# Merging blocks at the start and behind attention, and turning the attention outputs one unit later, in a hybrid attention and expert block

## The chip, the cores and the metric

The kernel runs on one core of a Trainium2 chip, as one program. The metric is the device time of one execution in microseconds. The engines named below are TensorE (PE, with its weight loads PEld), VectorE (DVE), ScalarE (ACT), GpSimd (POOL) and SyncE (SP, which here only issues transfers); each works through its own list of instructions in order, and they meet only at semaphores. All arithmetic is in 32-bit floats.

## The reference, cut to what matters

One layer, 1024 tokens, model width 1024:

```
mod = silu(c) @ w_ada + b_ada;  sh1, sc1, gt1, sh2, sc2, gt2 = six pieces of 1024
h   = rms_norm(x, g1) * (1 + sc1) + sh1
mix = (latent attention, 8 heads | differential attention, 4 heads)(h @ w_in) @ w_out
x   = x + gt1 * mix
h   = rms_norm(x, g2) * (1 + sc2) + sh2
y   = experts(h): the top 4 of 32 by softmax of h @ w_router; clamped SwiGLU 1024 -> 2048 -> 1024
out = rms_norm(x + gt2 * y, g_final)
```

Attention is chunk-causal: a query reads the keys of its own chunk of 64 and all chunks before it. The differential heads subtract a second softmax, times a learned lambda, from the first.

## The kernel before, in words

Tokens lie in 8 tiles of 128. The program is a sequence of blocks; at the end of a block every engine waits until all have finished their lists. There are five.

**Block one** builds constants, reads the small vectors and computes the first two pieces of `mod`, sh1 and sc1. Their w_ada columns are cut into four pieces `ada[q]` of 1024 x 512 (2 MB). TensorE multiplies each with `scb`, silu(c) spread over 128 columns, so every row of the result is the same; VectorE picks the diagonal (L435) and sums it (L439) into the columns of `mods`. SyncE issues everything here: seven small loads, `ada[0]`, the positions, the lambdas, the expert biases, `ada[1]` to `ada[3]`, the first value of the routing table (`tinit`, written to DRAM), the turned biases (`bias_scr`), the first tile of x, and w_in, w_ukv, w_uq.

**Block two** norms and turns the first x tile (`norm_x` L665, L669, with the power -1/2 taken on GpSimd, L518; `turn_x` L531; `modulate` L611, which needs sh1 and sc1), and then loops over the 8 tiles. A pass computes the projections on TensorE (L544), normalises, rotates, turns, and stores queries to DRAM. Into each pass VectorE fits four columns of 128 of the other four pieces of `mod` (`add_up`, L685, L687), each from its own 512 KB load that SyncE issues when the one before has been added up; a sum over the partitions on TensorE ends them. In VectorE's list a part stands ahead of each of the norms and of the evacuation of v (L718).

**Block three** is attention. Its order is written out by `attention_plan`: query tiles are taken in five supers, (3), (4, 2), (5, 1), (6, 0), (7), each with 12 units, the 4 differential heads first. A unit is S (scores), W (mixing of the two softmaxes, differential heads only), T (turning of the probabilities), PV (product with v). A score waits for the exponential two scores back, as it overwrites its place. The finished tiles of a super are treated as tails, between the units of the next one: oT (turn the outputs, L916), mix0 and mix1 (times w_out), norm, xT (turn), router, rank, slots (places in the table, scattered by GpSimd, L897). oT waits until all 12 units of its super are evacuated (`s_oev`, L1140). The tables `alone`, `first` and `second` say after which unit a tail comes. At the end of the block the experts are ordered by their counts, and VectorE writes the expert of each pass into `prow` (L1221).

**Block four** runs the experts, the fullest first: 17 wide passes, 14 narrow ones and a loop for what is left. GpSimd reads a pass's rows of the table (`rows_of`, L1332), gathers the tokens from `x_hat` (L1336), and scatters with addition into `x_acc` (L1343); SyncE loads six weight pieces of 2 MB a pass (L1295). Before the first pass SyncE issues two pieces, then the biases, and the third waits for the first gather. **Block five** is the final norm: SyncE has reloaded `x_acc` and a broadcast of `g_final`, ScalarE squares, VectorE and GpSimd take the root, VectorE scales, SyncE stores.

## Time and profile before

| | |
|---|---|
| time of the runs shown, us | 2541.8, 2529.36 and 5101.86; median 2541.8 |
| time of the profiled execution, us | 2535.16 |
| its span, us | 2533.5 |
| mean granted clock of TensorE, of full speed | 0.962 |
| busy, TensorE / its weight loads | 2396.3 us (95%) / 1731.1 us (68%) |
| busy, VectorE / ScalarE / GpSimd | 910.7 / 480.5 / 244.7 us |
| stages, from the timeline | ada and joins to 61.6 us, projections to about 409, attention to about 911, experts to about 2495, final norm to the end |

The run of 5101.86 us is an outlier and is not used. An engine is busy while one of its instructions runs; waiting is not busy. The granted clock is 1.00 where TensorE runs at 2.4 GHz and 0.50 where it runs at 1.2 GHz; a value between is a mean of the two over the stretch.

### The profile page before, as it was taken

The page shows a single profiled execution, that of the slowest core. Times are in us where ns is not written, and L with a number is a line of the kernel's source. Part 1 is how long each engine was busy: PE and PEld are TensorE (multiplying, and loading weights), DVE is VectorE, ACT ScalarE, POOL GpSimd, SP SyncE. Part 2 cuts the span into 40 slices and gives each one's busy share as a digit, 9 for nine tenths or more (in the row PEclk, how much of TensorE's full clock was granted, in tenths as well). Part 3 has the DMA queues.
Part 4 walks back from the last instruction along what each step waited for, and adds up shares of the span by engine and source line. Part 5 has one row for each costly group of instructions (what it writes and reads, how often), then busy time and mean ns, then how long its engine had stood idle before and what let it go on. Part 6 is the DMA issues. An engine that isn't in the chain of part 4 may idle for free.

```text
span 2533.5 us, 32581 instructions
## 1 busy us (share of the span) xinstructions
PE 2396.3 (95%) x12248; PEld 1731.1 (68%) x12248; DVE 910.7 (36%) x2461; ACT 480.5 (19%) x1219; POOL 244.7 (10%) x276
## 2 busy tenths in 40 slices
PE   5999997999999959999999999999999999999993
PEld 2555554676666649999999999999954444444441
DVE  2555555665655422222222222222222222222222
ACT  1121212342333211111111111111111111111112
POOL 0000002010110110110011010101010100000001
PEclk9999997899898969999999999999999999999996
DMA  9222224010110067777777778878899999999984
GB/s 343 82 68 87 68 87 143 1 46 34 38 61 22 21 225 268 241 241 255 253 253 261 254 261 285 271 273 288 285 342 350 362 353 351 355 354 351 358 301 149
DMA packets 276420, 547.53 MB, mean 216 GB/s; under 512 B 11518, under 2 KB 45908, under 8 KB 274364
## 3 DMA queue, kind: packets, MB, share of 16 engines
q1 hardware_dynamic: 263180, 508.05, 56.5%
q0 software_dynamic: 13104, 37.64, 6.3%
q8 instruction: 89, 1.46, 0.2%
q14 instruction: 47, 0.39, 0.0%
HBM read 506.48 MB, written 39.17 MB: 215 GB/s over the span
## 4 chain that ended last, share of the span: by engine, by line
PE 62%; DMA 1%; POOL 0%; issue 0%; DVE 0%; SPq 0%; POOLq 0%; DVEq 0%
PE scores L1417 22%; PE scores L1458 16%; PE bank L1435 11%; PE bank L1478 8%; PE scores L1390 2%; PE bank L1401 1%; PE bank L1449 1%; DMA arena<-in_g_final_dram 0%; DMA arena<-x_hat,arena 0%; DMA x_acc<-arena 0%; POOL arena L1672 0%; DVE arena L1694 0%; SPq L1325 0%; POOLq L804 0%; DVEq L1660 0%
## 5 line engine op out<-in xcount | busy, mean ns | idle before, releaser
L1417 PE MATMUL scores<-arena 128*128 128x136 f32 (+10 forms) x4352 | 575.1, 293 | 0.0
L1417 PEld LDWEIGHTS scores<-arena 128*128 128x128 f32 x4352 | 571.7, 196 | 0.0
L1458 PE MATMUL scores<-arena 128*128 128x512 f32 x960 | 420.5, 591 | 0.0
L1458 PEld LDWEIGHTS scores<-arena 128*128 128x128 f32 x960 | 179.1, 189 | 215.9 <-issue 215.9
L1435 PE MATMUL bank<-arena 128*128 128x136 f32 (+10 forms) x2176 | 291.4, 292 | 0.0
L1435 PEld LDWEIGHTS bank<-arena 128*128 128x128 f32 x2176 | 285.1, 189 | 0.0
L1478 PE MATMUL bank<-arena 128*128 128x512 f32 x480 | 213.7, 592 | 0.0
L1633 DVE TENSOR_SCALAR arena<-scores,arena 128x136 f32<-128x136 f32 (+10 forms) x136 | 51.2, 376 | 399.6 <-PE scores L1417 399.6
L544 PE MATMUL scores<-arena 128*128 128x512 f32 (+2 forms) x512 | 185.3, 522 | 3.1 <-ACT arena L611 3.1
L1533 ACT ACTIVATE arena<-arena 128x136 f32<-128x136 f32 (+10 forms) x136 | 45.0, 331 | 584.8 <-DVE arena L1633 584.8
L544 PEld LDWEIGHTS scores<-arena 128*128 128x128 f32 x512 | 97.1, 191 | 85.8 <-issue 57.8
L1478 PEld LDWEIGHTS bank<-arena 128*128 128x128 f32 x480 | 87.6, 190 | 93.6 <-issue 90.0
L1646 DVE TENSOR_SCALAR arena<-bank,arena 128x136 f32<-128x136 f32 (+10 forms) x136 | 59.3, 436 | 249.1 <-PE bank L1435 249.1
L1603 DVE TENSOR_TENSOR arena<-scores,arena 128x512 f32<-128x512 f32 x60 | 41.5, 692 | 298.3 <-PE scores L1458 298.3
L1032 ACT ACTIVATE arena<-scores,arena 128x512 f32<-128x512 f32 (+7 forms) x128 | 93.9, 737 | 231.8 <-DVE arena L1101 231.5
L1343 POOL DMA_INDIRECT x_acc<-arena x49 | 76.8, 1567 | 570.0 <-issue 471.6
L1336 POOL DMA_INDIRECT arena<-x_hat,arena x50 | 48.6, 972 | 855.5 <-PE scores L1390 836.3
L1516 ACT ACTIVATE arena<-scores,arena 128x128 f32<-128x128 f32 (+11 forms) x264 | 101.7, 470 | 127.7 <-PE scores L1390 127.7
L1548 ACT ACTIVATE arena<-arena 128x256 f32<-128x256 f32 x60 | 25.0, 416 | 499.2 <-DVE arena L1605 499.2
L991 PE MATMUL bank<-arena 128*128 128x512 f32 x256 | 114.4, 599 | 2.1 <-DVE arena L1166 1.3
L1101 DVE TENSOR_REDUCE arena<-scores 128x1 f32<-128x512 f32 (+7 forms) x128 | 96.9, 757 | 4.4
L991 PEld LDWEIGHTS bank<-arena 128*128 128x128 f32 x256 | 47.8, 192 | 58.0 <-issue 54.9
(260 smaller groups left out, 2264.1 us busy)
## 6 DMA issues: line engine op xcount, KB each, us to landing
arena<-in_w_gate_up_dram SPq DMA_DIRECT2D x128, 2048.0 KB, 8.7
arena<-in_w_down_dram SPq DMA_DIRECT2D x64, 2048.0 KB, 9.0
arena<-in_w_ada_dram SPq DMA_DIRECT2D x33, 512.0 KB, 3.8
arena<-in_b_gate_up_dram SPq DMA_DIRECT2D x15, 1024.0 KB, 10.0
arena<-in_x_dram SPq DMA_DIRECT2D x17, 512.0 KB, 3.8
arena<-in_w_ada_dram SPq DMA_DIRECT2D x4, 2048.0 KB, 16.2
...
```

What stands on the lines that cost most here:

```text
L544: m = pe.matmul(bank[b][:, 0:n], hT[:, k, :], win[:, k, lo:lo + n], start=(k == 0), stop=(k == KD - 1))
L991: m = pe.matmul(b[:, :], oT[:, k, :], wout[:, k, h * 512:(h + 1) * 512], start=(k == 0), stop=(k == KD - 1))
L1032: m = act.activation(exps_of(n, b0 * P, (b0 + kb) * P), scores_of(n, b0 * P, (b0 + kb) * P), ACT.Exp, bias=nmax[:, c_:c_ + 1], scale=1.0, ...
L1101: m = v.tensor_reduce(nmax[:, c_:c_ + 1], scores_of(n, b0 * P, hi), AX_X, ALU.max, negate=True)
L1343: pool.indirect_dma_start(x_acc, bass.IndirectOffsetOnAxis(ap=idx[0:rows_, at_, b, 0:1], axis=0), y[0:rows_, b, :], None, compute_op=ALU.a ...
L1417: m = pe.matmul(bank[j % 4][:, half * 256:half * 256 + n], w_slot[j // JP][:, k, lo:lo + 255:2], xT[:, k, 0:n], start=(k == 0), stop=(k == ...
L1435: m = pe.matmul(bank[4 + m_ % 2][:, 0:n], w_slot[NJ + m_ // MP][:, k, lo:lo + P], actT[:, k, 0:n], start=(k == 0), stop=(k == KD - 1))
L1458: m = pe.matmul(bank[q][:, :], xT[:, k, 0:P], w_slot[q][:, k, :], start=(k == 0), stop=(k == KD - 1))
L1478: m = pe.matmul(bank[4 + q][:, :], actT[:, k, 0:P], w_slot[NJ + q][:, k, :], start=(k == 0), stop=(k == KD - 1))
L1516: m = act.activation(xT[:, k, 0:n], bank[g][:, kk * CAP:kk * CAP + n], ACT.Identity, bias=sh2[:, k:k + 1], scale=a2[:, k:k + 1])
L1633: v.tensor_scalar(gate_t[:, 0:n], b[:, 0:n], bc[:, 0, j:j + 1], LIMIT, ALU.add, ALU.min).then_inc(s_gate, 1)
L1646: v.tensor_scalar(yT[:, m_, 0:n], bank[4 + m_ % 2][:, 0:n], bc[:, 2, m_:m_ + 1], gt2[:, m_:m_ + 1], ALU.add, ALU.mult).then_inc(s_yev, 1)
```

## The change

Blocks one and two become one, and so do blocks three, four and five, so their joins go.

- In the first block SyncE issues `ada[0]`, the first x tile, the other `ada` pieces, w_in, the first column part, w_ukv, w_uq, and only then the first value of the table and the biases. The sixteen small loads move to ScalarE's list. TensorE multiplies pieces 0 and 2 of w_ada (`ada_rows`); VectorE takes pieces 1 and 3 (`ada_part`: eight instructions of 128x512 each), TensorE sums them over the partitions (`ada_sums`) and VectorE copies them (`ada_take`). The norm of the first tile stands ahead of that in VectorE's list. ScalarE's modulation waits for a new semaphore `s_a1`, and its store of the differential queries waits until the table and the biases, whose places it now overwrites, are written.
- In attention's plan oT, mix0 and mix1 come one unit later; for a tile that is alone in its super all its tails do.
- At the experts SyncE waits for `prow` and GpSimd for its own scatters, the stores and `prow`; the biases and the wait for the first gather come after one weight piece, not two.

The diff, cut to its core; the bodies of blocks four and five move into attention's block with only the lines shown added:

```diff
-    alone = ((0, "oT"), (2, "mix0"), (3, "mix1"), (5, "norm"), (6, "xT"), (7, "router"), (8, "rank"), (10, "slots"))
-    first = ((0, "oT"), (1, "mix0"), (2, "mix1"), (4, "norm"), (5, "xT"), (6, "router"), (7, "rank"), (8, "slots"))
-    second = ((3, "oT"), (4, "mix0"), (5, "mix1"), (7, "norm"), (8, "xT"), (9, "router"), (10, "rank"), (11, "slots"))
+    alone = ((1, "oT"), (3, "mix0"), (4, "mix1"), (6, "norm"), (7, "xT"), (8, "router"), (9, "rank"), (11, "slots"))
+    first = ((1, "oT"), (2, "mix0"), (3, "mix1"), (4, "norm"), (5, "xT"), (6, "router"), (7, "rank"), (8, "slots"))
+    second = ((4, "oT"), (5, "mix0"), (6, "mix1"), (7, "norm"), (8, "xT"), (9, "router"), (10, "rank"), (11, "slots"))
...
+                for q in range(NADA):
+                    sp.dma_start(ada[q], w_ada_v[:, :, q * 512:(q + 1) * 512]).then_inc(s_ada[q], 16)
+                    if q == 0:
+                        sp.dma_start(xt, x2d[0:P, :]).then_inc(s_x, 16)
+                for g, (lo, n) in enumerate(WIN_GROUPS):
+                    sp.dma_start(win[:, :, lo:lo + n], w_in_v[:, :, lo:lo + n]).then_inc(s_win[g], 16)
                 load_part(0)
+                sp.dma_start(wukv, w_ukv[0].rearrange("(k p) n -> p k n", p=P)).then_inc(s_wu, 16)
+                sp.dma_start(wuq, w_uq[0].rearrange("(k p) n -> p k n", p=P)).then_inc(s_wu, 16)
+                sp.wait_ge(s_cst, 7)
+                sp.dma_start(table[0:P * CAP].rearrange("(p j) w -> p j w", p=P), tinit).then_inc(s_end0, 16)
+                sp.dma_start(table[P * CAP:NE * EROWS].rearrange("(p j) w -> p j w", j=CAP),
+                             tinit[0:NE * EROWS // CAP - P]).then_inc(s_end0, 16)
+                sp.wait_ge(s_keep, 1)
+                sp.dma_start(bias_scr, bias_e.rearrange("p a n -> p (a n)")).then_inc(s_end0, 16)
...
+                def ada_rows(q):
+                    pe.wait_ge(s_ada[q], 16)
+                    for k in range(KD):
+                        m = pe.matmul(bank[2 + q // 2][:, :], scb[:, k, :], ada[q][:, k, :], start=(k == 0), stop=(k == KD - 1))
+                    m.then_inc(s_adau, 1)
+
+                def ada_sums(n):
+                    pe.wait_ge(s_accd, n + 1)
+                    for j in range(4):
+                        m = pe.matmul(bank[1][:, 4 * n + j:4 * n + j + 1], accd[:, j * P:(j + 1) * P], ones[:, 0:1],
+                                      start=True, stop=True)
+                    m.then_inc(s_adam, 1)
+
...
+                pe.wait_ge(s_silu, 2)
+                ada_rows(0)
+
+                pe.wait_ge(s_brow, 64)
+                for h in range(2):
+                    pe.transpose(bank[4][:, h * P:(h + 1) * P], brow[:, h, 0::2], ident)
+                    pe.transpose(bank[4][:, (2 + h) * P:(3 + h) * P], brow[:, h, 1::2], ident)
+                    pe.transpose(bank[7][:, h * P:(h + 1) * P], drow[:, h, :], ident).then_inc(s_bT, 1)
                 pe.wait_ge(ev["xn"], 1)
                 turn_x()
+                ada_sums(0)
+                ada_rows(2)
+                ada_sums(1)
...
+                for row, src, n in ((R_C, c[0], KD), (R_BADA, b_ada[0], 48), (R_G1, g_norm1[0], KD),
+                                    (R_G2, g_norm2[0], KD), (R_GQ, g_q_norm[0], KQ), (R_GKV, g_kv_norm[0], KKV),
+                                    (R_SUB, g_subln[0], 1)):
+                    act.dma_start(rows[row:row + n, :], src.rearrange("(r p) -> r p", p=P)).then_inc(s_rows, 16)
+                act.dma_start(posi[0:NT, :], positions.rearrange("b (t p) -> (b t) p", p=P)).then_inc(s_pos, 16)
+                act.wait_ge(s_colf, 1)
+                act.activation(sig, cols[:, R_C:R_C + KD], ACT.Sigmoid).then_inc(s_func, 1)
+                for q, src in enumerate((lambda_q1, lambda_k1, lambda_q2, lambda_k2)):
+                    act.dma_start(lam4[:, q, :], src.broadcast_to((P, DH))).then_inc(s_lamld, 16)
+                for h in range(2):
+                    act.dma_start(brow[:, h, :], b_gate_up[0, 16 * h:16 * h + 16].rearrange(
+                        "e (j n) -> (e j) n", j=KD)).then_inc(s_brow, 16)
+                    act.dma_start(drow[:, h, :], b_down[0, 16 * h:16 * h + 16].rearrange(
+                        "e (j n) -> (e j) n", j=KD)).then_inc(s_brow, 16)
+                act.wait_ge(s_arg, 1)
+                act.activation(sin_t, ang, ACT.Sin).then_inc(s_func, 1)
+                act.activation(cos_t, wide, ACT.Sin).then_inc(s_func, 1)
+                act.wait_ge(s_arg, 3)
+                act.activation(lam_s[:, 2:4], lam_s[:, 0:2], ACT.Exp).then_inc(s_func, 1)
                 act.wait_ge(ev["tX0"], 1)
                 act.wait_ge(ev["tX1"], 1)
+                act.wait_ge(s_a1, 1)
                 modulate()
...
+                    act.wait_ge(s_end0, 16 * 3)
                     act.wait_ge(ev["tDQ"], now(t))
...
                     m.then_inc(s_acc, 1)
 
+                def ada_part(n, q):
+                    if n:
+                        v.wait_ge(s_adam, n)
+                    v.wait_ge(s_ada[q], 16)
+                    link(v.tensor_scalar(accd, ada[q][:, 0, :], silu[:, 0:1], None, ALU.mult))
+                    for k in range(1, KD):
+                        m = v.scalar_tensor_tensor(accd, ada[q][:, k, :], silu[:, k:k + 1], accd, ALU.mult, ALU.add)
+                        if k < KD - 1:
+                            link(m)
+                    m.then_inc(s_accd, 1)
+
+                def ada_pick(n):
+                    v.wait_ge(s_adau, n + 1)
+                    link(v.tensor_tensor(picked, bank[2 + n][:, :].rearrange("p (j n) -> p j n", j=4),
+                                         ident.rearrange("p (o n) -> p o n", o=1).broadcast_to((P, 4, P)), ALU.mult))
+                    link(v.reduce_sum(mods[:, 8 * n:8 * n + 4], picked, AX_X))
+
+                def ada_take(n):
+                    v.wait_ge(s_adam, n + 1)
+                    link(v.tensor_copy(mods[:, 8 * n + 4:8 * n + 8], bank[1][:, 4 * n:4 * n + 4]))
...
+                v.wait_ge(s_turned, 1)
+                v.tensor_copy(cols[:, 0:NR], bank[0][:, 0:NR]).then_inc(s_colf, 1)
+                v.wait_ge(s_func, 1)
+                v.wait_ge(s_colf, 1)
+                v.tensor_tensor(silu, cols[:, R_C:R_C + KD], sig, ALU.mult).then_inc(s_silu, 1)
+                v.wait_ge(s_silu, 1)
+                v.tensor_copy(scb, silu.rearrange("p (k o) -> p k o", o=1).broadcast_to((P, KD, P))).then_inc(s_silu, 1)
+                v.wait_ge(s_pos, 16)
+                v.tensor_copy(posf[0:NT, :], posi[0:NT, :]).then_inc(s_colf, 1)
...
                 PRE, PER = 3, 18 + NPART * (KD - 1)
                 v.wait_ge(s_x, 16)
                 link = Chain(v, s_v1, 0)
                 norm_x(link, 1)
                 assert link.done == PRE
+                link = Chain(v, s_v0, 10)
+                ada_part(0, 1)
+                ada_pick(0)
+
+                v.wait_ge(s_bT, 2)
+                link(v.tensor_copy(bias_e[:, 0, :], bank[4][:, 0:256]))
+                link(v.tensor_scalar(bias_e[:, 1, :], bank[4][:, 256:512], 1.0, None, ALU.add))
+                v.tensor_copy(bias_e[:, 2, :], bank[7][:, 0:256]).then_inc(s_keep, 1)
+                ada_take(0)
+
+                v.wait_ge(s_lamld, 64)
+                for q in range(2):
+                    v.tensor_tensor_reduce(lam4[:, 2 * q, :], lam4[:, 2 * q, :], lam4[:, 2 * q + 1, :], 1.0, 0.0,
+                                           ALU.mult, ALU.add, lam_s[:, q:q + 1]).then_inc(s_arg, 1)
+                v.wait_ge(s_func, 4)
+                link(v.tensor_tensor(lam_s[:, 4:5], lam_s[:, 3:4], lam_s[:, 2:3], ALU.subtract))
+                link(v.tensor_scalar(neg_lam, lam_s[:, 4:5], -LAMBDA_INIT, None, ALU.add))
+                link(v.tensor_scalar(gsub, cols[:, R_SUB:R_SUB + 1], 1.0 - LAMBDA_INIT, None, ALU.mult))
+                ada_part(1, 3)
+                ada_pick(1)
+                ada_take(1)
+                link(v.tensor_tensor(mods[:, 0:16], mods[:, 0:16], cols[:, R_BADA:R_BADA + 16], ALU.add))
+                v.scalar_tensor_tensor(a1, mods[:, 8:16], 1.0, cols[:, R_G1:R_G1 + 8], ALU.add, ALU.mult).then_inc(s_a1, 1)
...
+                e0 = pass_value(sp, 0, 0, NE - 1)
+                for q in range(NW):
+                    if q == 1:
+                        sp.dma_start(bias_e.rearrange("p a n -> p (a n)"), bias_scr).then_inc(s_be, 16)
+                        sp.wait_ge(s_gx, gathered(0))
+                    sp.dma_start(w_slot[q], w_piece(e0, q)).then_inc(s_wd[q], 16)
+
...
+                pool.wait_ge(s_st, 32 * (NT + CAP // P))
+                pool.wait_ge(s_prow, 1)
```

## Rows read from the trace of the kernel before

**Rows 1.** Page, part 1: busy us of each engine (share of the span) x instructions.

```profile
PE 2396.3 (95%) x12248; PEld 1731.1 (68%) x12248; DVE 910.7 (36%) x2461; ACT 480.5 (19%) x1219; POOL 244.7 (10%) x276
```

**Rows 2.** Timeline of 0 to 62: start us, us, engine, line, operation, tiles, [idle before <-releaser].

```profile
11.34 0.22 DVE L397 CAST arena<-arena 8x128 f32<-8x128 int32 x1 [6.22 <-DMA arena<-in_positions_dram]
...
17.99 28.89 PE L376 MATMUL scores<-arena 128*128 128x512 f32 x64
...
51.78 0.69 DVE L665 CUSTOM_DVE_ANT_0 arena<-arena 128x512 f32<-128x512 f32 x1 [2.96 <-PEq L301]
...
55.75 0.75 DVE L669 TENSOR_SCALAR arena<-arena 128x1024 f32<-128x1024 f32 x1 [2.16 <-POOL arena L518]
...
58.63 2.90 ACT L611 ACTIVATE arena<-bank,arena 128x128 f32<-128x128 f32 x8 [37.62 <-PE bank L531]
```

**Rows 3.** Timeline of 62 to 110: loop of projections, first pass.

```profile
61.58 24.62 PE L544 MATMUL scores<-arena 128*128 128x288 f32 x64 [3.05 <-ACT arena L611]
...
66.04 0.29 DVE L685 TENSOR_SCALAR arena<-arena 128x128 f32<-128x128 f32 x1 [9.11 <-DMA arena<-in_w_ada_dram]
...
72.98 0.29 DVE L685 TENSOR_SCALAR arena<-arena 128x128 f32<-128x128 f32 x1 [1.86 <-DMA arena<-in_w_ada_dram]
...
93.25 0.69 DVE L718 TENSOR_SCALAR arena<-bank 128x512 f32 x1 [3.45 <-PE bank L544]
```

**Rows 4.** Waits of TensorE, 400 to 860: us in total, times, longest us.

```profile
PE bank L916 <- DVE arena L1140: 6.8, 4, 2.7
```

**Rows 5.** Timeline of 466 to 486, attention, first turning of outputs.

```profile
472.79 0.57 ACT L1032 ACTIVATE arena<-scores,arena 128x384 f32<-128x384 f32 x1
...
474.49 2.31 PE L916 MATMUL bank<-arena 128*128 128x128 f32 x8 [2.34 <-DVE arena L1140]
...
476.72 5.65 PE L948 MATMUL scores<-arena 64*128 64x512 f32 x12
```

**Rows 6.** Windows: us, busy PE, PEld, DVE, ACT, POOL, PEclk, DMA share, GB/s.

```profile
475.00:485.00 10.00, 9.89 (x33) 6.27 (x32) 6.57 (x18) 4.04 (x14) 0.00 (x0) 0.52 0.01 2
560.00:570.00 10.00, 10.00 (x33) 7.18 (x34) 6.03 (x16) 4.19 (x13) 0.00 (x0) 0.50 0.00 0
670.00:680.00 10.00, 10.00 (x37) 7.68 (x38) 4.97 (x15) 4.43 (x13) 0.00 (x0) 0.54 0.01 2
755.00:780.00 25.00, 25.00 (x102) 17.97 (x101) 12.13 (x35) 5.60 (x13) 2.55 (x4) 0.59 0.00 0
```

**Rows 7.** Timeline of 890 to 940, from attention to experts.

```profile
908.57 0.41 DVE L1221 CAST arena<-bank 1x256 int32<-1x256 f32 x1 [1.10 <-PE bank L1019]
909.74 0.96 POOL L897 DMA_INDIRECT table<-arena  x1 [0.30 <-issue]
...
915.98 1.03 SPq L1295 DMA_DIRECT2D arena<-in_w_gate_up_dram  x2
...
923.36 1.03 POOL L1336 DMA_INDIRECT arena<-x_hat,arena  x1 [3.89 <-DMA arena<-table]
...
932.52 3.65 PE L1390 MATMUL scores<-arena 128*128 128x128 f32 x16 [7.17 <-DMA arena<-x_hat,arena]
```

**Rows 8.** Windows of the start, columns as in Rows 6.

```profile
0.00:51.70 51.70, 30.87 (x72) 14.04 (x72) 12.39 (x35) 4.88 (x7) 3.14 (x50) 0.99 0.90 332
20.00:40.00 20.00, 20.00 (x47) 8.69 (x47) 4.28 (x9) 0.62 (x2) 0.00 (x0) 1.00 1.04 396
```

**Rows 9.** Timeline of 2470 to 2534, last expert pass and final norm.

```profile
2486.82 0.75 DVE L1621 SCALAR_TENSOR_TENSOR arena<-arena 128x512 f32<-128x512 f32 x1
...
2518.05 0.21 DVE L1686 TENSOR_SCALAR arena<-arena 128x1 f32<-128x1 f32 x2 [23.42 <-DMA arena<-in_g_final_dram]
```

**Rows 10.** Transfers to landing: table in 500 to 900, in 895 to 945; x_hat, whole.

```profile
DMA to landing us min/median/max: 2.1/2.1/2.8
...
DMA to landing us min/median/max: 5.5/6.8/7.6
...
DMA to landing us min/median/max: 2.6/4.2/8.6
```

808 lines of the change are left out of this document (350 added, 458 removed).

## The prediction

> **What bounds it now.** I read the busy table first, then the timeline by stage, then TensorE's waits, then windows with the granted clock. TensorE is busy 95% of the span [rows 1], and in the two expert stages it is never idle, so only work or idle time of TensorE outside them can change. The change touches three places.
>
> The first is the start. TensorE multiplies the four pieces of w_ada one after the other until 46.9 us, VectorE ends its pick of the last one just before the join of the blocks, takes up the norm of x at 51.78, and TensorE's projection loop begins only at 61.58, after the modulation on ScalarE [rows 2, 3]. The reader is to see a serial chain: ada, join, norm, turn, modulate, projections.
>
> The second is attention. Among TensorE's waits one line stands out: L916, the turning of the outputs, waits for L1140, VectorE's evacuation of the last unit, 4 times for 6.8 us in all [rows 4]. The timeline of one such place shows TensorE idle for 2.34 us, and the scores behind it running in 5.65 us [rows 5]. The windows tell why: after three of the four stalls the granted clock is 0.50 to 0.54 for about 10 us, that is nearly all at 1.2 GHz [rows 6].
>
> The third is the join of attention and experts. VectorE has the table of passes at 909.0, the last scatter into the table is issued by 910.7, yet the first expert weights go out at 915.98, the first gather at 923.36, and TensorE turns the first tokens at 932.52 [rows 7].
>
> **The start, step by step.** Nothing of the norm depends on ada, so in the merged block it runs while the weights arrive. What is left in series is VectorE's queue. Up to 51.7 us it is busy 12.4 us in 35 instructions [rows 8]; eight of them are the picks at about 0.7 each, so 6.9 us of small set-up in 27 instructions remain, with about 0.1 us between two of them (an estimate from the dense stretches) some 9.6. Two picks stay, 3.0 with their gaps. The norm takes from 51.78 to 56.50, 4.7 us, with ScalarE's first modulation behind it 58.63 to 61.58, 2.9 us [rows 2, 3]. New are the two pieces on VectorE: 16 instructions of 128x512. The nearest row is a scalar_tensor_tensor of that very shape at 0.75 [rows 9]; with 0.04 of chaining 12.6 us. Sum: 9.6 + 3.0 + 4.7 + 12.6 + 2.9 = 32.8. It starts when the columns are there. If the small loads land on ScalarE's queue as soon as on SyncE's, that is about 5 us; if they fall in behind big ones, as the positions did, which VectorE got only at 11.34 [rows 2], about 11. So the loop starts at 38 to 44 instead of 61.58. The weights do not forbid it: four pieces and one tile of x are 8.9 MB, at the 396 GB/s of a full stretch [rows 8] 22.5 us and some 3 us of start, so the last piece is there at 25.5, before VectorE turns to it at about 27. TensorE's own two pieces, 28.9/4 = 7.2 us each, lie beside VectorE's.
>
> The cover that is then lost is that of the column loads inside the loop. VectorE adds them in program order, ahead of its own evacuations. In the first pass before, the additions begin at 66.04 and 72.98, a cycle of 6.94 us, and after four of them VectorE still has 3.45 us to wait for the projections [rows 3]: TensorE sets the pace. Now the first part stands in SyncE's queue behind 18.5 MB, so it lands at about 3 + 18.9/0.396 = 51 (0.4 MB small loads included). Behind it the changed queue holds wukv, wuq, the table's initial value, the biases, the next x and then part two, together 4.0 MB: 10 us, so 61. Two more cycles give 75, the fourth addition ends at 78, and v_d is evacuated at 78.3 instead of 93.25. Of the 18 to 23 us that TensorE's loop starts earlier, at least 15 thus arrive at the end of the first pass; the up-projections, which are done by then, give back one or two. I take **16**, with 12 (parts land 4 us later) and 22 (the parts arrive in time) as ends. On SyncE the initialisation of the table and the biases waits for VectorE's biases, about 25 us, long before that issue is reached; ScalarE waits for these stores before it writes dqT_o, some 20 us after they landed. Both cost nothing.
>
> The small loads are sixteen DMAs that now stand on ScalarE's queue. The row shows what a small load suffers behind a big one on a single queue: the positions came at 11.34 [rows 2]. Loads of two queues side by side are shown by GpSimd's gathers, which land in 4.2 us by median beside the weights [rows 10]. I therefore give the starving of the small loads, a rival below, 0.03. The Trainium skill, page "DMA: Bandwidth & Descriptors", section "Issuing engines are not separate DMA queues", says that DMAs started by the scalar, sync and gpsimd engines run on the same sixteen engines and interleave, and that spreading them saves only issue time. By that rule the columns come early and the loop starts at 38, by the row of the positions at 44; but it also denies that anything is moved faster.
>
> **Attention, step by step.** Turned one unit later, the outputs are long evacuated. What TensorE meets next instead is the scores of the new unit, which wait for an exponential two items back. At the place shown that ends at 472.79 + 0.57 = 473.36, against 474.49 for the turning [rows 5]: 1.1 us of the 2.34 go. The same share of all four stalls is 3.2 us, the whole is 6.8 [rows 4]; I take 4, as short stalls are covered sooner. The turning itself moves behind a unit whose product runs over 128 columns a head, as the second tiles' turning already does without a long wait; it may still meet 0.5 us of evacuation each time. Then the clock: 10 x 0.48 + 10 x 0.50 + 10 x 0.46 = 14.4 us are lost at 1.2 GHz after the first three places [rows 6]. With less idle there, I expect two of three stretches to stay at 2.4 GHz: 9.6. The fourth stretch, 755 to 780 with 10.2 us lost, opens behind the narrow router products, ahead of the turning; it stays. Against it: the second tiles' turning moves into a unit with 64-column products, where a new half-clock stretch may open; I take off 2. Sum 4 + 9.6 - 2 = 11.6, so **12**, ends -3 (the clock falls at the new places as well) and 21. The first tile's norm, turning, router and slots come one unit later, but every consumer (x of the tile after next, the queries of super 2) has several units left.
>
> **The join with the experts.** SyncE now waits for the table of passes, not the join: the first weight piece goes out at about 910 instead of 915.98, alone; the second waits for the gather (before, the third did). GpSimd goes on when its scatters have landed. Lone table transfers land in 2.1 us, beside weights in 6.8 [rows 10], so 912.8 to 917.5. From the join, about 914.9 (1.1 us before SyncE's first issue, an estimate for loading a value and issuing), to the first gather GpSimd needed 8.5 us, of which 3.89 were waiting for the rows beside 4.6 MB of weights and biases [rows 7]. Now 2.5 MB are moving until about 917, and the rows come while GpSimd still fills its buffer: 4.6 us and a little, say 4.9, to the first gather instead of 8.5, and landing within 4.2 us of the second's issue [rows 10] instead of 7.8. So the first turn comes at 912.8 + 4.9 + 2.3 + 4.2 = 924.2 at best, 929 with late scatters; against 932.52 that is 8.3 to 3.5. VectorE's set-up for the experts begins 6 us earlier and ends before. The second weight piece, issued then, lands some 7 us later (2.1 MB at the same rate, and a start), and is wanted only behind the first piece's products. I take **8**, ends 3 and 10.
>
> **The last join.** The final norm waits for the broadcast gain at 2518.05 [rows 9], which SyncE requests behind the same scatter wait as before; ScalarE's squares come earlier and were not what VectorE waited for. **0**; if the scatter were not what the loads wait for, the join before them could give 1.
>
> **Sum.** 16 + 12 + 8 + 0 = 36. The profiled execution took 2535.2 us (span 2533.5 and 1.7 around it); the median of the runs shown is 2541.8, 6.6 above it, the run next to it 2529.4, so I keep the profiled time: **2499 us**.
>
> **Rivals.** (a) The clock rival: the scores come sooner, but the granted clock falls at the same places, since the transposes and narrow products around them stay; or it falls at the new ones. For it speaks that the fourth stretch opened ahead of its turning [rows 6]. Attention then gives 4: 2535 - 16 - 4 - 8 = 2507. (b) Everything at its upper end, 22 + 21 + 10 = 53: 2482; for it speaks that all three places are pure waits. (c) The start is hidden behind the transfers: if bulk moves at the 332 GB/s of the first 51.7 us [rows 8] and the parts queue behind it, the fourth addition ends near 89; the start gives 5: 2510. (d) Slower: ScalarE's small loads starve behind SyncE's stream. Then the biases, which gate VectorE's chain, and with them SyncE's own wait, come only when that stream has run dry, at about 57. The loop then starts at 57 + 33 = 90, 28 us later than now, and 28 - 20 = 8 us are lost: 2543. It decides from the point where the columns come after about 49 us. Against it: gathers on GpSimd's queue land in 4.2 us by median beside weights [rows 10], so a second queue gets its turn. (e) The change does not do what it says: the merged blocks still meet at the scatters, late, and the join gives 0: 2507.
>
> **Numbers.** Forecast 0.50 (own range 2490 to 2508), (a) 0.21, (b) 0.15, (c) 0.08, (d) 0.03, (e) 0.03. A range of 2482 to 2515 leaves out about 2 in 10. 2% of 2541.8 is 50.8, about what a measurement of this kernel can tell from no change: faster by over 2% means under 2491. That holds for (b) and the lower edge of the forecast: 0.19; slower by over 2% has only a worse (d): 0.01; the rest, 0.80, is within.
>
> **What would show it.** Right: the projection loop of TensorE begins at 38 to 44, v_d is evacuated near 78 in the first pass; no wait of the turning for the last unit's evacuation, and a clock near 1.00 behind the three places; the first expert turn 3 to 8 us nearer to the last scatter; the expert stages as long as before. Wrong: the columns reach VectorE after 12 us, or a piece of w_ada after 33; half-clock stretches at other units; a first gather that waits over 3 us for its rows.

## The result, and the profile after

The changed kernel takes 2518.4 us (median of 8 runs, 2504.5 to 2526.9) against 2536.5 of the kernel before in the same rounds. The ratio is 0.9942, with a 95% interval of 0.992 to 0.9964: faster by about 15 us (0.6%) by the ratio, and by 18 between the two medians. Forecast were 36 us, 2499, with a range of 2482 to 2515; the time lies just above the range, and the gain is half of what was forecast at most. The profiled execution of after spans 2515.6 us, 17.9 less than before. Those 17.9 can be put to the stages (us, from the two profiles):

| Point of the program | before | after | gained so far |
|---|---|---|---|
| projection loop begins on TensorE | 61.58 | 42.59 | 19.0 |
| its second pass begins | 105.84 | 94.21 | 11.6 |
| attention's own first product | 410.77 | 399.19 | 11.6 |
| products that make the row of experts | 907.52 | 895.65 | 11.9 |
| first turn of an expert's tokens | 932.52 | 915.08 | 17.4 |
| end of the span | 2533.5 | 2515.6 | 17.9 |

So the start gave 19 and kept 11.6, attention gave 0.3, the join 5.6, the rest 0.4.

**The start.** The timeline of the first 45 us of after (start, us, engine, line, operation, tiles, idle time before and its releaser) answers to [rows 2]:

```profile
8.16 0.36 PE L444 MATMUL scores<-arena 78*128 78x78 f32 x1 [8.16 <-DMA arena<-in_g_subln_dram]
...
30.80 0.49 DVE L641 TENSOR_SCALAR arena<-arena 128x512 f32<-128x512 f32 x1 [2.06 <-DMA arena<-in_w_ada_dram]
...
39.62 2.91 ACT L535 ACTIVATE arena<-bank,arena 128x128 f32<-128x128 f32 x8 [11.46 <-DVE arena L711]
```

The columns are turned at 8.16 (before: 4.47), and the last piece of w_ada that VectorE sums begins at 30.80, behind a wait for its transfer. It was ready for that piece 2.06 us earlier; ahead of the piece before it (18.75) it had waited 1.43. Apart from these waits the chain runs in the order that was foreseen. The first pass of the loop, on TensorE and then on VectorE, answers to [rows 3]:

```profile
42.59 25.28 PE L468 MATMUL scores<-arena 128*128 128x288 f32 x64 [3.87 <-ACT arena L535]
...
78.98 1.97 PE L426 MATMUL bank<-arena 128*128 128x128 f32 x8 [3.69 <-DVE arena L614]
80.74 5.55 PE L491 MATMUL scores<-arena 128*128 128x512 f32 x8
```

```profile
55.66 0.29 DVE L630 TENSOR_SCALAR arena<-arena 128x128 f32<-128x128 f32 x1 [15.56 <-DMA arena<-in_w_ada_dram]
...
65.71 0.29 DVE L630 TENSOR_SCALAR arena<-arena 128x128 f32<-128x128 f32 x1 [4.96 <-DMA arena<-in_w_ada_dram]
...
72.77 0.29 DVE L630 TENSOR_SCALAR arena<-arena 128x128 f32<-128x128 f32 x1 [2.72 <-DMA arena<-in_w_ada_dram]
...
79.76 0.29 DVE L630 TENSOR_SCALAR arena<-arena 128x128 f32<-128x128 f32 x1 [0.84 <-DMA arena<-in_w_ada_dram]
...
82.67 0.69 DVE L734 TENSOR_SCALAR arena<-bank 128x512 f32 x1
```

Four column sums wait 15.56, 4.96, 2.72 and 0.84 us for their transfers. They stand in VectorE's program order ahead of everything that TensorE needs next, so TensorE waits 3.69 us for the normed x (78.98) and then runs the up-projection in 5.55 us instead of the 3.60 of a pass at full clock. The first pass takes 51.6 us instead of 44.3, and that is where 7.4 of the 19 went.

**Attention.** The waits of TensorE in the stage (us in total, times, longest) answer to [rows 4]:

```profile
PE scores L1131 <- ACT arena L1337: 5.6, 4, 1.9
```

The wait of the turning for the last unit, 6.8 us in four places, is gone. The scores now wait for an exponential four times, 5.6 us in all; one of these, of 1.9 us, was there before, and three are new. The three, in the timeline of TensorE:

```profile
457.74 4.80 PE L1131 MATMUL scores<-arena 64*128 64x512 f32 x12 [1.37 <-ACT arena L1337]
...
540.59 5.46 PE L1131 MATMUL scores<-arena 64*128 64x512 f32 x12 [1.34 <-ACT arena L1337]
...
655.57 4.66 PE L1131 MATMUL scores<-arena 64*128 64x512 f32 x12 [1.05 <-ACT arena L1337]
```

The windows behind them, and behind two routers, answer to [rows 6] (us, busy time of PE, PEld, DVE, ACT, POOL, granted clock, DMA share, GB/s):

```profile
460.00:468.00 8.00, 8.00 (x37) 6.43 (x36) 5.64 (x14) 3.39 (x9) 0.00 (x0) 0.57 0.01 2
542.00:550.00 8.00, 8.00 (x33) 6.11 (x32) 5.69 (x14) 4.09 (x12) 0.72 (x1) 0.57 0.01 0
620.00:628.00 8.00, 7.50 (x29) 5.69 (x30) 5.16 (x18) 3.13 (x10) 3.92 (x4) 0.57 0.86 222
630.00:648.00 18.00, 18.00 (x67) 14.12 (x67) 7.22 (x25) 4.02 (x12) 0.00 (x0) 0.53 0.01 1
658.00:666.00 8.00, 8.00 (x37) 6.77 (x35) 5.61 (x15) 3.38 (x9) 0.00 (x0) 0.57 0.00 0
...
746.00:764.00 18.00, 18.00 (x64) 13.24 (x64) 7.97 (x23) 3.54 (x8) 0.00 (x0) 0.53 0.00 0
```

At 0.53 to 0.57 TensorE runs nearly all the time at 1.2 GHz. I sum 2 us x (1 - granted clock) over windows of 2 us, from 30 us behind the first product of the stage on for 432 us, and call it the loss. The three stretches of [rows 6] that were to stay at full clock are still there, at the same places of the program; they are only shorter. Before the second of them TensorE had waited 1.16 us (then 0.50), in the timeline of before:

```profile
558.78 0.63 PE L916 MATMUL bank<-arena 128*128 128x128 f32 x4 [1.16 <-DVE arena L1140]
```

All places (in us; the wait is that of TensorE ahead of the stretch):

| place in the plan | before: wait; stretch; loss | after: wait; stretch; loss |
|---|---|---|
| start of super (4, 2) | 2.34; 473 to 485; 5.1 | 1.37; 459 to 467; 3.4 |
| start of super (5, 1) | 1.16 and 0.50; 559 to 571; 5.1 | 1.34; 541 to 549; 3.4 |
| start of super (6, 0) | 2.74; 669 to 681; 5.1 | 1.05; 657 to 665; 3.4 |
| turn (xT) and router of tile 2 | 1.18; 641 to 645; 1.7 | 1.28; 619 to 649; 11.9 |
| turn and router of tile 1 | 1.18; 757 to 779; 10.2 | 1.29; 735 to 741 and 745 to 765; 10.2 |
| all others | 6.4 | 2.5 |
| sum (of unrounded terms) | 33.7 | 34.9 |

TensorE's idle time in the same windows is 18.2 and 14.6. The plan took 3.6 us of waiting away and made three stretches shorter; behind the router of tile 2 a long one came up instead.

**The join**, which answers to [rows 7]:

```profile
896.70 0.41 DVE L1588 CAST arena<-bank 1x256 int32<-1x256 f32 x1 [1.10 <-PE bank L1202]
...
897.87 0.96 POOL L1020 DMA_INDIRECT table<-arena  x1 [0.30 <-issue]
...
898.15 0.41 SPq L965 DMA_DIRECT2D arena<-in_w_gate_up_dram  x1
...
905.53 0.77 POOL L1029 DMA_DIRECT2D arena<-table  x1 [6.70 <-issue]
...
909.24 1.03 POOL L1033 DMA_INDIRECT arena<-x_hat,arena  x1 [0.81 <-POOL arena L1045]
...
915.08 3.65 PE L1208 MATMUL scores<-arena 128*128 128x128 f32 x16 [7.64 <-DMA arena<-x_hat,arena]
```

The first weights go out at 898.15, as soon as the row of experts is there, but GpSimd's last scatter, issued at 897.87, has landed only when GpSimd goes on at 905.53: 6.70 us. The last join gave nothing, as forecast; VectorE still waits for the broadcast gain, as in [rows 9]:

```profile
2500.12 0.21 DVE L1682 TENSOR_SCALAR arena<-arena 128x1 f32<-128x1 f32 x2 [23.05 <-DMA arena<-in_g_final_dram]
```

### The profile page after: what moved, and what is told of

Read it like the earlier page. It is cut to its first block, busy times and chain, and to the rows that moved or that the text cites. A ratio compares the mean times of both kernels' runs of the same rounds, so it can differ in the third digit from the quotient of the medians.

```text
span 2515.6 us, 32525 instructions
## 1 busy us (share of the span) xinstructions
PE 2395.3 (95%) x12232; PEld 1734.0 (69%) x12232; DVE 918.5 (37%) x2475; ACT 480.0 (19%) x1218; POOL 243.7 (10%) x276
## 4 chain that ended last, share of the span: by engine, by line
PE 62%; DMA 1%; issue 0%; POOL 0%; DVE 0%; SPq 0%; POOLq 0%; DVEq 0%
PE scores L1235 23%; PE scores L1276 16%; PE bank L1253 11%; PE bank L1296 8%; PE scores L1208 2%; PE bank L1219 1%; PE bank L1267 1%; DMA arena<-in_g_final_dram 0%; DMA x_acc<-arena 0%; POOL arena L1083 0%; DVE arena L1690 0%; DMA arena<-x_hat,arena 0%; SPq L995 0%; POOLq L820 0%; DVEq L919 0%
## 5 line engine op out<-in xcount | busy, mean ns | idle before, releaser
L1174 PE MATMUL bank<-arena 128*128 128x512 f32 x256 | 116.9, 610 | 2.9 <-issue 1.3
```

The source lines that it names most:

```text
L1174: m = pe.matmul(b[:, :], oT[:, k, :], wout[:, k, h * 512:(h + 1) * 512], start=(k == 0), stop=(k == KD - 1))
```

## The experiments

### Is the plan worth anything?

Kernel before with the new plan alone:

```diff
-    alone = ((0, "oT"), (2, "mix0"), ...
+    alone = ((1, "oT"), (3, "mix0"), ...
```

> The kernel before with nothing changed but the plan of the attention stage (outputs turned one unit later). Theory A (the clock takes back what the stalls give): TensorE's waits in the attention stage fall by about 4 us, as they did between the two profiles (18.8 to 15.1 us), but stretches at half clock appear at other places, so that the stage stays within 4 us of its old length: ratio 0.998 to 1.002. Theory B (the term of the prediction holds, and something of the changed start or of the merged experts block took it back in the changed kernel): the stage is 8 to 12 us shorter, ratio about 0.996. The stretches at half clock tell them apart: under A as many microseconds are lost as before (about 32), under B some 8 fewer.

2533.1 us, ratio 1.0011 (0.9995 to 1.0028): nothing. Its waits, and three windows:

```profile
PE scores L948 <- ACT arena L1032: 6.7, 5, 1.9
```

```profile
480.00:492.00 12.00, 11.35 (x43) 8.11 (x42) 6.57 (x18) 5.29 (x16) 0.00 (x0) 0.57 0.00 1
648.00:666.00 18.00, 18.00 (x67) 14.14 (x66) 7.21 (x25) 3.79 (x12) 0.00 (x0) 0.53 0.00 1
778.00:790.00 12.00, 11.57 (x42) 8.62 (x44) 7.34 (x16) 5.19 (x11) 2.18 (x3) 0.57 0.02 2
```

The turning's wait for the last unit has left this kernel too. The clock falls behind a wait of 1.31 us of the turning for another step of VectorE (479.54), at 648 behind a router, and behind a wait of 1.16 us of the scores (778.43). The loss is 33.9 us. The other way round, the changed kernel with the old plan:

> The changed kernel with the old plan of the attention stage; the merged start and the merged experts block stay. Theory A (the plan is worth nothing): the same time as the changed kernel within 4 us, ratio to the kernel before about 0.993 to 0.996. Theory B (the plan earns its 12 us in this surrounding and another part costs as much): 8 to 12 us slower than the changed kernel, ratio about 0.998 to 1.0.

2512.8 us, ratio 0.9929 (0.9906 to 0.9951), no slower than the changed kernel. As these medians even hinted at a cost of the new plan, the pair ran again, side by side on one chip, and with it the old plan in two kernels from further down, whose runs with the new plan are from another chip:

> The changed kernel once more, unchanged, beside the three that follow on the same chip. Seven profiles with this plan of the attention stage have shown the stage (from the first product of its own to the products that make the row of experts) at 481.8 to 503.0 us, with 17.8 to 44.4 us lost to the half clock between 430 and 870 us. If the stretches hang on how the stage falls in time and not on the plan, this profile may show others than the first one, and a stage anywhere between 482 and 503 us; if the plan sets them, the same ones at the same places and 496 us.

> The changed kernel with the old plan, once more. Theory A (the plan is worth nothing): its time is within 0.2% of the changed kernel's in the same rounds. Theory B (the plan gives 12 us in most executions, and the first comparison fell badly): 8 to 12 us slower. Theory C (the new plan costs): 4 us or more faster, as the medians of the first comparison hinted (2512.8 against 2518.4).

> The kernel with the parts' order of the start (2509.3 us), with the old plan. Theory A: 2507 to 2513. Theory B: 2517 to 2521. Theory C: 2503 to 2506.

> The kernel with three edits (start, join, idle products at the router of tiles 2 and 4; 2503.4 us), with the old plan. If the plan's stalls are the only thing that differs: 2503 to 2515; the idle products stand at other places in the old plan, so the stretches that they took away may be back, 5 to 9 us.

| | new plan | old plan |
|---|---|---|
| changed kernel, first | 0.9942 (0.992 to 0.9964) | 0.9929 (0.9906 to 0.9951) |
| changed kernel, again | 0.9931 (0.9909 to 0.9954) | 0.9918 (0.9898 to 0.9938) |
| with the parts' order | 0.9907 (0.9872 to 0.9943) | 0.9925 (0.9898 to 0.9952) |
| with three edits | 0.9877 (0.985 to 0.9904) | 0.9896 (0.9874 to 0.9917) |

Every pair of intervals overlaps, and the sign changes: theory A, within some 5 us the plan is worth nothing. The kernel before with the plan alone says it most sharply, as it ran beside the kernel before: its interval leaves room for a gain of 0.05%, some 1 us. By its median the changed kernel with the old plan, the second time, also meets theory C (4.4 us faster); with the parts' order (2510.0) it is theory A, and with the three edits the time, 2501.7, lies just below all that was expected. The second profile of the changed kernel shows why a single profile can't settle this. Same program, other stretches:

```profile
638.00:674.00 36.00, 36.00 (x137) 28.98 (x136) 18.72 (x53) 10.64 (x28) 3.83 (x4) 0.53 0.01 1
754.00:778.00 24.00, 24.00 (x78) 16.15 (x78) 10.67 (x33) 3.78 (x8) 0.96 (x1) 0.51 0.00 1
```

36 and 24 us at half clock, where the first profile had 18 and 18; the stage took 504.2 us instead of 496.5. Some of the profiles (stage from its first product to the products that make the row of experts):

| kernel | plan | loss, us | stage, us |
|---|---|---|---|
| parts early (below) | new | 17.0 | 481.8 |
| parts' order (below) | new | 27.3 | 490.7 |
| parts' order, old plan | old | 32.4 | 495.2 |
| before | old | 33.7 | 496.8 |
| plan alone | new | 33.9 | 496.6 |
| after | new | 34.9 | 496.5 |
| after with old plan | old | 35.0 | 498.8 |
| after, again | new | 44.4 | 504.2 |
| after with old plan, again | old | 45.8 | 503.6 |

A straight line through twelve such profiles, four of the old plan and eight of the new one, all without added products, is 470.7 + 0.75 x loss; the largest distance from it is 1.9 us, and both plans lie on it. The length of the stage goes with the loss, and the loss differs by 27 us (17.0 and 44.4) between kernels whose attention code is the same. Not all of it wanders: in all twelve profiles the clock falls at the starts of the same three supers, about 60 to 82, 142 to 162 and 252 to 274 us behind the first product of the stage. What comes and goes are above all the long stretches behind the routers of tiles 2 and 1.

### What does the clock fall behind?

Idle products, whose results are overwritten, ahead of the rows of scores 18, 34 and 50 and of two turnings (`i` counts the tiles in the order of the plan, 3, 4, 2, 5, 1, 6, 0, 7, from 0; `i` = 2 and 4, which the expectations call tiles 2 and 4, are tiles 2 and 1 of the tokens):

```diff
+ def fill(dst, m):
+     pe.wait_ge(s_wg, KD)
+     for _ in range(m):
+         pe.matmul(dst, ident, wout[:, 0, 0:256], start=True, stop=True)
...
+ if u in (18, 34, 50): fill(group_bank(g_next)[:, 0:256], 3)
...
+ if kind == "xT" and i in (2, 4): ...; fill(scores_of(n_next, 0, 256), 3)
```

> The changed kernel with idle products put into five of TensorE's waits of 1.3 us in the attention stage: three of 128x256 (about 1.3 us in all) ahead of the third row of scores of super tiles 1, 2 and 3, and three ahead of the turn of two tiles' normed rows; their results are overwritten. Theory A (such a wait is what the clock falls behind): the stretches at half clock that follow at 460, 543, 621, 658 and 736 us go, each of which costs 2 to 4 us, so the time falls by 8 to 16 us though work was added. Theory B (the clock falls for the kind of work that follows, or at random): the stretches stay, and the time is the same or up to 4 us longer.

2518.5 us, 0.9954 (0.9939 to 0.997): the time of theory B, in a profile that is theory A's for the stretches. Windows at the places shown above:

```profile
460.00:468.00 8.00, 6.49 (x36) 4.47 (x36) 6.89 (x17) 4.24 (x12) 0.00 (x0) 1.00 0.00 0
542.00:550.00 8.00, 6.69 (x40) 4.94 (x39) 6.98 (x18) 4.24 (x12) 1.92 (x2) 1.00 0.01 0
630.00:648.00 18.00, 17.22 (x59) 13.40 (x59) 6.20 (x19) 3.99 (x12) 0.00 (x0) 0.50 0.01 1
746.00:764.00 18.00, 18.00 (x62) 13.05 (x62) 6.70 (x17) 3.38 (x6) 0.00 (x0) 0.50 0.00 0
```

At 460 and 542 the clock is 1.00, and it was 0.57. But TensorE is now busy only 6.49 and 6.69 of the 8 us: in the first window it does about as many products as before (36 against 37), in the second some more (40 against 33), and waits for the other engines, where at half speed it had been busy throughout. The loss fell from 34.9 to 26.8, worth some 6 us by the line above, and 15 products of about 0.43 us take as much.

What the products did was not simply to take the waits away. Behind the filled place another wait came up, here and in the same way at 549.96 and 665.35, and the clock stayed at 1.00:

```profile
468.23 0.63 PE L1099 MATMUL bank<-arena 128*128 128x128 f32 x4 [1.31 <-DVE arena L1513]
```

So the fill removes the stretches, in this profile, but a wait of 1.31 us alone does not make one. In the twelve profiles of the line, 49 of 59 waits of 1.0 to 1.4 us in the counted stretch are followed within 8 us by 2 us at a granted clock under 0.8, and 10 are not. What else it takes stays open.

The two long stretches at 630 and 746 stayed, although the wait at the turn ahead of each router (1.28 and 1.29 us in the changed kernel) is filled here. They follow the router's narrow products (128x32; eight in the code, 16 records in the trace), with no wait right ahead of them; at 630.78 of this profile a wait of 1.97 us for queries stands behind the router. The next kernel puts four idle products among those of `i` = 2 and 4 alone:

```diff
  for k in range(KD):
+     if i in (2, 4) and k % 2 == 0: pe.wait_ge(s_exp, n_next - 1); fill(scores_of(n_next, 0, 256), 1)
      m = pe.matmul(b[:, 0:NE], h2T[:, k, :], wr[:, k, :], ...)
```

> The changed kernel with four idle products of 128x256 put among the sixteen narrow router products (128x32) of tiles 2 and 4, some 1.7 us of TensorE's time for each tile. Theory A (the clock falls behind the narrow products): the two long stretches at half clock that follow them, 630 to 648 and 746 to 764 us with 8.5 us lost in each, go, and the time falls by 8 to 14 us. Theory B (the stretches come from the waits ahead of the router, or by chance): they stay in the profile, and the time is the same to 3 us longer.

2512.1 us (4 runs), 0.9917 (0.989 to 0.9943), 6 us below the changed kernel, though the intervals overlap. In the profile the long stretches are gone:

```profile
634.00:652.00 18.00, 18.00 (x118) 14.78 (x118) 11.08 (x39) 5.09 (x15) 0.02 (x1) 1.00 0.01 2
750.00:768.00 18.00, 16.84 (x105) 12.31 (x104) 14.35 (x36) 6.58 (x12) 3.84 (x4) 1.00 0.01 1
```

The window from 634 begins with the router itself. In the 18 us behind it (638 to 656) TensorE does 104 records of products, where in the changed kernel (631 to 649) it did 66 and was busy throughout; here it waits 1.4 us of them. At full clock TensorE is thus nearly the limit in this place, and the clock is worth time. Behind these two routers 16 of 26 places in thirteen profiles without such products (the twelve of the line, and the one with idle products in the waits) have a stretch that loses over 8 us; with them none of 8 has (here and in the three kernels that take this edit over). That speaks for the narrow products, and does not prove it: two of the thirteen (parts early, after with old plan) have none either, and behind the same 16 records of three other tiles (517.69, 600.35 and 715.44 in the changed kernel) the clock stays at 1.00 for 18 us and more. The router's products between the scores that follow, with no work added:

```diff
+ held = [lambda k=k, f=product: f(k) for k in range(KD)]   # issued four at a time between the scores' products
```

> The changed kernel with the router's narrow products of tiles 0, 2 and 4 issued between the wide products of the scores that follow them, instead of ahead of them; no work is added. Theory A (a run of narrow products is what the clock falls behind): the stretches from 630 and from 746 us go or shrink, 5 to 15 us off the time. Theory B: they stay, and the time is the same within 3 us.

2524.2 us, 0.9959 (0.9943 to 0.9975): not faster, and by the medians 6 us slower, within the intervals. Its profile has 0.51 from 636 to 678, its longest stretch, and none of that kind from 746. What matters in the narrow products, their width or the place in the stage where they fall, stays open.

### Where did 7 us of the start go?

Part 0's load ahead of the last two groups of projection weights, and the norm of x ahead of the third sum:

```diff
 for g, (lo, n) in enumerate(WIN_GROUPS):
+    if g == 2:
+        load_part(0)
     sp.dma_start(win[:, :, lo:lo + n], ...)
-load_part(0)
...
-add_up(link, t, 2); norm_x(link, t * 3 + 4); add_up(link, t, 3)
+norm_x(link, t * 3 + 4); add_up(link, t, 2); add_up(link, t, 3)
```

> The changed kernel with the first column part's load issued ahead of the last two groups of the projection weights, and VectorE's norm of x ahead of its third column sum. Theory A (the late column parts pace the first pass of the projection loop: VectorE waits 15.6, 5.0 and 2.7 us for them and TensorE then 3.7 us for the normed x): the first sum starts at about 40 instead of 55.7, TensorE's wait for x goes, and the first pass falls from 51.6 to 45 to 48 us, 4 to 7 us off the time. Theory B (the transfers bound the first pass: about 21 MB have to arrive in it, whatever their order): the same microseconds turn up as a wait for projection weights or for the later parts, 0 to 2 us off the time.

2516.7 us, 0.9941 (0.9922 to 0.9959): the time of theory B. The first pass took 53.8 us. VectorE's sums:

```profile
43.75 0.29 DVE L631 TENSOR_SCALAR arena<-arena 128x128 f32<-128x128 f32 x1 [4.96 <-DMA arena<-in_w_ada_dram]
...
65.62 0.29 DVE L631 TENSOR_SCALAR arena<-arena 128x128 f32<-128x128 f32 x1 [15.25 <-DMA arena<-in_w_ada_dram]
...
80.01 0.29 DVE L631 TENSOR_SCALAR arena<-arena 128x128 f32<-128x128 f32 x1 [3.99 <-DMA arena<-in_w_ada_dram]
```

The first wait fell to 4.96, and the second rose to 15.25: part 1 is issued behind the up-projection weights, the table, the biases and x, and lands behind them. (That its profiled execution is the fastest, 2502.8, is the loss of 17.0 in attention; the other runs are like the changed kernel's.) So the next two move part 1 as well, the first of them with all later parts one step ahead in the loop (`for j in range(1, NPART)`, and the fourth load behind the stores):

> The changed kernel with the first column part loaded ahead of the last two groups of the projection weights, the second one issued as soon as the first is summed, ahead of the two up-projection weights, the table and the bias store, the later ones in the same order one step ahead, and VectorE's norm of x ahead of its third sum. Moving the first part alone left the first pass at 53.8 us, as the second part then came 15.3 us late, behind what stood ahead of it in the queue. Theory A (the order of the bytes is what the first pass waits for): no sum waits over 5 us, the first pass takes 44 to 47 us, and the time falls by 5 to 7 us against the changed kernel. Theory B (the amount of the bytes is: 21 MB at about 380 GB/s end at some 60 us in any order, and the weights that were overtaken are then late): TensorE or VectorE waits for another transfer, and the first pass keeps 50 us or more.

2513.8 us, 0.9931 (0.9905 to 0.9958); the first pass is 47.0, though one sum still waits 7.38 us for its load, and a load left over behind the loop made the last one 53.1 instead of 49.4. Without that load (part 0 and the norm of x stay where the first of the three put them):

```diff
 for g, (lo, n) in enumerate(WIN_GROUPS): ...
+sp.wait_ge(s_acc, 1)
+load_part(1)
+sp.wait_ge(ev["tX1"], 1)
+sp.dma_start(xt, x2d[P:2 * P, :])
 sp.dma_start(wukv, ...)
...
-with sp.Fori(0, NT) as t:
+body(0, 1)
+with sp.Fori(1, NT) as t:
```

> The changed kernel with column part 0 ahead of the last two projection groups, part 1 and the second tile's x right behind those groups, ahead of the up-projection weights, the table and the bias store; from the third part on the order is the changed kernel's, so that no load is left over behind the loop (the kernel with part 1 first had one, and its last pass took 53.1 us instead of 49.4). Theory A (the order of the bytes costs the first pass its 7 us): the second pass begins at 87 to 89 us instead of 94.2 and the attention stage 5 to 7 us earlier than in the changed kernel, 392 to 394; what the clock does behind that may move the total by 10 us either way. Theory B (the amount of the bytes does): the second pass begins at 91 us or later.

2509.3 us (4 runs), 0.9907 (0.9872 to 0.9943). The second pass begins at 87.45, the first takes 45.9, and attention begins at 392.41, 6.8 earlier than in the changed kernel. The sums:

```profile
43.76 0.29 DVE L639 TENSOR_SCALAR arena<-arena 128x128 f32<-128x128 f32 x1 [4.73 <-DMA arena<-in_w_ada_dram]
...
57.90 0.29 DVE L639 TENSOR_SCALAR arena<-arena 128x128 f32<-128x128 f32 x1 [7.82 <-DMA arena<-in_w_ada_dram]
...
67.91 0.29 DVE L639 TENSOR_SCALAR arena<-arena 128x128 f32<-128x128 f32 x1 [2.53 <-DMA arena<-in_w_ada_dram]
...
74.75 0.29 DVE L639 TENSOR_SCALAR arena<-arena 128x128 f32<-128x128 f32 x1 [3.85 <-DMA arena<-in_w_ada_dram]
```

TensorE no longer waits for x, and from 66 to 94 us its granted clock is 1.00, where the changed kernel has 0.88. The same bytes in another order: theory A. The norm of x was moved as well, and no run moves the loads alone; with part 0 early the norm's move had not shortened the pass (53.8), so the order of the loads behind it is what differs. Where the order pays can be seen between 56 and 66 us, first in the changed kernel, then here:

```profile
56.00:66.00 10.00, 10.00 (x25) 4.35 (x24) 4.01 (x14) 0.60 (x1) 0.55 (x1) 1.00 0.83 308
```

```profile
56.00:66.00 10.00, 10.00 (x24) 4.34 (x23) 5.80 (x17) 0.60 (x1) 1.10 (x2) 1.00 0.97 364
```

The clock stands at 1.00 in both, VectorE has summed more (5.80 against 4.01 us), and the DMA share is 0.97 against 0.83: in the changed kernel the transfers run nearly empty from 64 us on (share 0.14 from 64 to 66), as all that was issued before is through by then and the next part is asked for only when the one before it is summed.

### What holds the join?

The first weights behind the scatters:

```diff
+for par in range(2):
+    sp.wait_ge(s_scat[par], 16 * TOPK * NT // 2)
 e0 = pass_value(sp, 0, 0, NE - 1)
```

> The changed kernel with one wait more on SyncE: the first expert's first weights are issued only when the table's scatters have landed. Theory A (the weights' stream holds the scatters up): GpSimd's wait between its last scatter and the first read of the table falls from 6.7 to about 3 us, the first turn comes 3 to 4 us earlier than the 18.0 us behind the last row of the plan, and the weights still land before the first product. Theory B (the scatters take their 6 us by themselves): GpSimd's wait stays at 6 to 7 us, the first turn stays where it is, and the first products wait for weights that are issued 6 to 7 us later: 0 to 4 us slower.

```profile
905.88 0.40 SPq L967 DMA_DIRECT2D arena<-in_w_gate_up_dram  x1
...
906.42 0.77 POOL L1031 DMA_DIRECT2D arena<-table  x1 [2.74 <-issue]
...
912.35 1.04 POOL L1035 DMA_INDIRECT arena<-x_hat,arena  x1 [2.98 <-DMA arena<-table]
...
918.53 3.41 PE L1210 MATMUL scores<-arena 128*128 128x128 f32 x16 [5.00 <-DMA arena<-x_hat,arena]
```

GpSimd's wait for its scatters falls from 6.70 to 2.74, as theory A says. But the weights leave at 905.88, and now the rows come late (2.98 at 912.35). From the products that make the row of experts to the first turn it is 18.0 us, against 19.4: 1.4 gained, in one profile (the expectations count from the end of the row's cast, 1.5 us later). Its one run took 2518.9 us, which can't show a gain of that size. Behind the rows as well:

```diff
+sp.wait_ge(s_ix[0], 16)
 e0 = pass_value(sp, 0, 0, NE - 1)
```

> The changed kernel with the first expert's first weights issued when the first table rows have landed. With the weights held behind the scatters alone GpSimd's wait for the scatters fell from 6.7 to 2.7 us, but its read of the table and the gather then ran beside the weights, and only about 1.4 us arrived. Theory A (each small transfer is slowed while the weights stream): scatters and rows land within 3 us each, the first turn comes some 5 us earlier than 18.0 us behind the last row of the plan, at 12 to 14 us. Theory B (the weights are the bound of the join): the first product waits for them, and the products start no earlier than 21.4 us behind that row, as in the changed kernel (918.5 less 897.1).

```profile
901.70 0.77 POOL L1030 DMA_DIRECT2D arena<-table  x1 [2.75 <-issue]
...
904.98 0.41 SPq L966 DMA_DIRECT2D arena<-in_w_gate_up_dram  x1
...
905.40 1.04 POOL L1034 DMA_INDIRECT arena<-x_hat,arena  x1 [0.81 <-POOL arena L1046]
...
915.05 3.65 PE L1209 MATMUL scores<-arena 128*128 128x128 f32 x16 [6.30 <-DMA arena<-x_hat,arena]
```

Rows read at 901.70, gather at 905.40, nothing gained by 915.05: the gather's second half was issued at 906.74 and its tokens came 8.3 us later, beside the weights issued at 904.98; in the changed kernel it was 4.5 us. 19.3 us to the turn, 22.7 to the first product: theory B in its number, though TensorE waited for the tokens. Its one run took 2516.5 us. In each of the three orders one small step was late beside the first 2 MB: the scatters, the rows or the gather.

### Together

> The changed kernel with three edits: the parts' order of the start, the weights behind the table's rows in the join, and the four idle products among the router's in tiles 2 and 4. If what the profiles showed of each adds up: 6 us from the start, 3 to 5 from the join and 5 to 8 from the clock, 14 to 19 us below the changed kernel, 2500 to 2505 us, ratio to the kernel before 0.986 to 0.989. If the clock gives its part back elsewhere, 8 to 11 us below: ratio 0.990.

> The same three edits, with the fifteen idle products ahead of the scores and of two turns beside those at the routers. Theory A (nearly every stretch at half clock follows a wait of TensorE or its narrow products, and TensorE at full clock shortens the stage): the stage loses less than 10 us to the clock, and the time is 5 to 10 us below that of the three edits alone. Theory B (with the clock at full speed TensorE waits for VectorE and ScalarE instead): the stretches go and the waits and the idle products take their place, the same time within 4 us.

With the three edits shown above (parts' order, weights behind the rows, products at the router): 2503.4 us, 0.9877 (0.985 to 0.9904). In the profile attention begins at 391.72, 7.5 earlier than in the changed kernel, the stage takes 492.4, 4.1 less, at a loss of 28.3, and the join takes 19.8 instead of 19.4: what is gained comes from the start and from attention, none from the join, where 3 to 5 were expected. With the fifteen other idle products too, 2500.3 us, 0.9878 (0.9847 to 0.9909): the loss in its profile is 8.5, as theory A has it, and the stage 480.1, but that is the fastest of six runs (2492.3 to 2509.0), and by the ratios the two are equal: theory B's time again. Both lie 15 to 18 us below the changed kernel's 2518.4. The profile puts 7.5 of these to the start and 4.1 to attention, where two profiles of one program differ by 7.7 (496.5 and 504.2).

## Why the prediction went wrong, step by step

- **Start, 16 with ends 12 and 22: 11.6,** just below the lower end. The loop began at 42.59, inside 38 to 44. Part of that is luck: the chain behind the columns took 34.0 us (8.57 to 42.59) against a sum of 32.8, but 3.5 of them were waits for w_ada that the sum did not have. The last piece was to be there at 25.5, and VectorE began on it at 30.80; the work itself had been put 2.3 too high. The term that was mis-sized is the column loads in the first pass: part 0 was forecast to land at 51, the sums to cycle to 75, v_d to be evacuated at 78.3; it was 55.66, 79.76 and 82.67, a little more than the lower end as it was named (parts 4 us later). From 3 to 55 us the transfers moved 375 GB/s, not the 396 of the sum. Another order of the loads, with the norm of x moved up, gave 6.8 us back, so the queue was the cost, not the chain.
- **The small loads.** By the positions' row they would have come at 11, by the best case at 5; the columns were turned at 8.16. The Trainium skill, page "DMA: Bandwidth & Descriptors", section "Issuing engines are not separate DMA queues", says that DMAs of two issuing engines interleave on the same sixteen engines: the trace agrees as far as the loads did not wait for the stream's end (rival d), and shows 3.7 us of delay beside it, 0.6 of which is the later issue (the last of these loads goes out at 3.73 instead of 3.12). Rival (c) had the cause right, parts that queue behind slower bulk, and its size too dark (332 GB/s and 5 us, against 375 and 11.6).
- **Attention, 12 with ends -3 and 21: 0.3.** "I expect two of three stretches to stay at 2.4 GHz: 9.6" is the step that failed. None of the three stayed. The prediction itself left a wait at these places ("1.1 us of the 2.34 go") and assumed that the clock would hold through such a rest; 1.37, 1.34 and 1.05 us were left, and the clock fell behind each. The second of its own three places spoke against it: 1.16 us and 0.50 of waiting there, and a clock of 0.50 behind them [rows 6]. The three lost 10.2 instead of 15.3, so 5.1 came of the 9.6. The fourth stretch stayed, as forecast (10.2 at its place, before and after). A new one behind the router of tile 2 cost 10.2, where 2 had been put aside for new places; in all the loss went from 33.7 to 34.9. That is rival (a), the same places and a new one, which gave attention 4 and had 0.21. Beside it stands a second error: I took all stretches of one profile for a property of the plan. For the starts of the supers that holds, in all twelve profiles; for those behind the routers it does not, and the same program showed a loss of 34.9 and of 44.4.
- **The waits in attention, 4.** TensorE's idle time fell by 3.6, so that figure was right, but it did not arrive. At 0.75 us for each us of loss, 3.6 less waiting and 1.2 more loss should leave 2.7; the stage is 0.3 shorter, as TensorE's products were busy longer by about as much (those with w_out 116.9 us instead of 114.4). Why is not shown.
- **Join, 8 with ends 3 and 10: 5.6.** The first weights went out as forecast, 1 us behind the row of experts. The scatters took 6.70, the late end of what the sum had (2.1 to 6.8), which by the sum leaves 3.5; the first gather then came 3.7 us later instead of 4.9, and its tokens 3.5 us behind the end of the second one's issue instead of 4.2. The scatters waited beside the weights that were issued earlier (2.74 without them, in one profile).
- **Last join, 0: right.** From the first expert product to the end it is 1597.5 us before and 1597.1 after.
- **Sum.** 11.6 + 0.3 + 5.6 + 0.4 is 17.9 in the profiles, and about 15 by the ratio. Of the 18.1 that are missing, attention has 11.7, the start 4.4 and the join 2.4; the rest gave 0.4 more.

The Trainium skill, page "TensorE: Matmul & The Clock Gate", section "A second HAM failure mode: psum-queue depth-cycling", tells of a kernel whose clock kept falling through short idle spells between groups of products. The trace agrees in so far as waits of 1.05 to 1.37 us at 457.74, 540.59, 620.16 and 655.57 are followed by windows at 0.57, and idle products ahead of such waits took the windows away; three waits of 1.31 us that were left beside the idle products were not followed by any.
